# Splitting the second half of each expert block into two 32-slot matmuls on column tiles of their own

## The chip, the cores and the metric

The kernel runs on one core of a Trainium2 chip. The metric is the device time of one execution in microseconds (us), the median of the runs. TensorE (PE in the profile) multiplies, VectorE (DVE) and ScalarE (ACT) work elementwise, GpSimd (POOL) issues the gathers and scatters, SyncE (SP) issues the loads of weights. PEld is TensorE's loading of the stationary operand, which is shown apart from its matmuls.

## The reference, cut to what matters

Two transformer blocks follow each other, all in float32 on 1024 tokens of width 1024. Each ends in a mixture of experts. The first has 32 experts and 2 per token, the second 64 experts and 8 per token plus a shared one; an expert is two 1024x256 matrices and one 256x1024 matrix. Tokens are sorted by expert into blocks (128 slots in the reference), and each block goes through its expert:

```python
def block_ffn(args):
    xb, e = args
    return (jax.nn.silu(xb @ w_gate[e]) * (xb @ w_up[e])) @ w_down[e]

yb = lax.map(block_ffn, (xin, blk_e)).reshape(NB * MOE_BLOCK, D)
y_assign = yb[dest] * sw[:, None].astype(yb.dtype)
routed = jax.ops.segment_sum(y_assign, stok, num_segments=T)
```

The rest (projections, a gated recurrence, attention, chunked linear attention, pooling, norms, routers) is not touched by the change.

## The kernel before, in words

The program goes through its stages in order. The two stages that matter here are the two calls of `experts` (line 1719), for 32 and for 64 experts. They share one body.

Slots are padded to half blocks: each expert owns whole halves of 64 slots (`PART = P // 2`), and a step of the loop takes two neighbouring halves, 128 slots, which may belong to two different experts. `blk_e` holds for each step the expert of its first half and that of its second half. The number of steps is read at run time (`G.used`); steps beyond it are skipped.

TensorE's part is `step(i, ...)` (line 1886). In the order in which TensorE gets it, a step is:

- the gate and up product of block i: for each of the 8 chunks c of the contraction, one matmul for the first 64 slots (line 1894), whose stationary operand is the 128x64 piece of the turned tokens `x_t` and whose moving operand is 512 columns of the resident weights `w_gu` at a slot chosen by a register, and one matmul for the second 64 slots (line 1897), whose moving operand is the staged copy `st_gu`. The first writes partitions 0 to 63 of `gu_ps`, the second 64 to 127. So the two use different halves of the array's columns.
- `turn_rows(i + 1, ...)` (line 1880): eight transposes of the next block's tokens into `x_ps`, 128 wide.
- `finish(i)` (line 1909): the down product of the block before. For two column halves h and two chunks c there are again two matmuls, line 1919 for partitions 0 to 63 of `y_ps` from `w_dn`, line 1922 for partitions 64 to 127 from the staged copy `st_dn`.
- two transposes of `hid` into `h_ps` (line 1906), 128 wide.

A float32 matmul stands in the trace as two MATMUL records, each with a weight load of its own; a transpose as one. The program gives each matmul a width of its columns in the array by the rows that it writes: 128, 64 or 32.

Around it, DVE copies the second half's weights to `st_gu` (line 1964) and `st_dn` (line 1971), takes `x_ps` (line 1978) and `h_ps` (line 1980) out, and multiplies gate and up (line 1976). ACT does the silu (line 1944) and scales `y_ps` (line 1950). POOL gathers the next tokens and scatters the results (line 1848). SP loads each expert's 3 MB of weights into a ring of 5 slots (first call) or 4 slots (second call) as soon as the steps that read a slot's last expert are over. Nothing sorts this order at build time: it stands in the code, and the engines meet at semaphores.

One more place is read below: in `dispatch`, line 1543 makes `row_ps`, one row of 128 numbers, with a stationary operand of one column, which the program places in a 32-wide column tile at column 0. What stands before it on TensorE is 128 wide (line 1412), what follows is 64 wide (`tok_ps`, line 1551).

Of the kernel before, what the change touches and what calls it, by code (L numbers as in the profile page):

```python
# [25 lines left out]
P = 128  # L26
# [3 lines left out]
C = D // P  # L30
# [12 lines left out]
E2, GROUPS2, K2, TOPG2 = 64, 8, 8, 4  # L43
F_EXP = 256
PART = P // 2
NB1 = (S * K1 // PART + E1) // 2
NB2 = (S * K2 // PART + E2) // 2
HG_HEADS = 4
# [10 lines left out]
def start_at_one(eng, *sems):  # L59


    for sem in sems:
        eng.sem_inc(sem, 1)  # L63
# [1012 lines left out]
def merge(nc, A, G, rows_d, sum_d, logits, w_gate):  # L1076
# [6 lines left out]
    with ph.ctx:  # L1083
# [51 lines left out]
        def _(pe):  # L1135
# [21 lines left out]
            def route(t):  # L1157
# [4 lines left out]
                for kc in range(C):  # L1162
                    for half in range(2):
                        at = t * P + half * PART
                        last = nc.tensor.matmul(lps[half * PART:(half + 1) * PART, t, :], G.ya[:, kc, at:at + PART],
                                                w_route[:, kc, :], start=kc == 0, stop=kc == C - 1)
# [284 lines left out]
def dispatch(nc, G, K, E, NB, rows_d, sum_d, n, scores=None):  # L1451
# [5 lines left out]
    with ph.ctx:  # L1457
# [73 lines left out]
        def _(pe):  # L1531
# [13 lines left out]
            for t in range(T):  # L1545
                pe.wait_ge(hot, t + 1)
                pe.wait_ge(scaled, t + 1)
                for k in range(K):
                    for half in range(2):
                        hs = slice(half * PART, (half + 1) * PART)  # L1550
                        last = nc.tensor.matmul(tok_ps[hs], lo[:, t % 2, k, hs], hi[:, t % 2, k, :],
# [21 lines left out]
        def _(v):  # L1573
# [3 lines left out]
            st(d.tensor_scalar(spare[:], G.tok[:, 0:1], float(S + 1), None, ALU.add))  # L1577
            st(d.tensor_scalar(side[:], G.tok[:, 0:1], float(PART), float(n * (S + P)), ALU.is_ge, ALU.mult))
            for a in range(2):
# [139 lines left out]
def experts(nc, G, E, NB, W, rows_d, sum_d, loaded, stage, work, then=()):  # L1719
# [5 lines left out]
    FC = F_EXP // P  # L1725
    with ph.ctx:
# [8 lines left out]
        hid_t = ph.sb("hid_t", [P, FC, P])  # L1735


        st_gu = stage.rearrange("p t d -> p (t d)").rearrange("p (s g c n) -> p s g c n", s=2, g=2, c=C)
        work = work.rearrange("p t d -> p (t d)")
        st_dn = work[:, 0:FC * D].rearrange("p (c n) -> p c n", c=FC)  # L1740
        x_t = work[:, 2 * D:4 * D].rearrange("p (s c n) -> p s c n", s=2, c=C)
        y = work[:, 4 * D:6 * D].rearrange("p (s n) -> p s n", s=2)
        x_ps = ph.ps("x_ps", [P, C, P])
        gu_ps = ph.ps("gu_ps", [P, 2, 2, F_EXP])
        h_ps = ph.ps("h_ps", [P, BANK // P, P])[:, 0:FC, :]
        y_ps = ph.ps("y_ps", [P, D])
# [8 lines left out]
        def steps(eng, step, own=False):  # L1755

            n = eng.value_load(G.used, min_val=1, max_val=NB)
            for i in range(3):
                step(i, i % 2, 0)
            with eng.Fori(1, PAIRS) as j:  # L1760
                for u in range(2):
                    i = j * 2 + (1 + u)
                    with eng.If(i < n) if own else eng.If(i <= n):
                        step(i, (1 + u) % 2, j * 16)
            return n
# [112 lines left out]
        @block.tensor  # L1878
        def _(pe):
            def turn_rows(b, slot, landed):  # L1880
                pe.wait_ge(x_in[slot], landed)
                for c in range(C):
                    last = nc.tensor.transpose(x_ps[:, c, :], xb[:, slot, c:D:C], G.ident[:])  # L1883
                last.then_inc(x_turned, 1)

            def step(i, slot, rounds):
                first = isinstance(i, int) and i == 0
                e = pe.value_load(G.blk_e[0:1, 0, bass.ds(i, 1)], min_val=0, max_val=E - 1)
                pe.wait_ge(g_ready, e + 1)
                pe.wait_ge(g_staged, i + 1)  # L1890
                pe.wait_ge(x_ready, i + 1)
                ws = e % W
                for c in range(C):
                    nc.tensor.matmul(gu_ps[0:PART, slot], x_t[:, slot, c, 0:PART],  # L1894
                                     w_gu[:, bass.ds(ws, 1), :, c, :].rearrange("p o g n -> p (o g) n"),
                                     start=c == 0, stop=c == C - 1)
                    last = nc.tensor.matmul(gu_ps[PART:P, slot], x_t[:, slot, c, PART:P], st_gu[:, slot, :, c, :],  # L1897
                                            start=c == 0, stop=c == C - 1)
                last.then_inc(gu_ready, 1)

                turn_rows(i + 1, 1 - slot, 16 if first else rounds + 32)
                if not first:
                    finish(i)
                pe.wait_ge(hid_ready, i + 1)
                for c in range(FC):
                    last = nc.tensor.transpose(h_ps[:, c, :], hid[:, slot, c::FC], G.ident[:])  # L1906
                last.then_inc(h_turned, 1)

            def finish(i):
                e = pe.value_load(G.blk_e[0:1, 0, bass.ds(i - 1, 1)], min_val=0, max_val=E - 1)  # L1910
                pe.wait_ge(d_ready, e + 1)
                pe.wait_ge(d_staged, i)
                pe.wait_ge(h_ready, i)
                pe.wait_ge(y_taken, 1 + i - 1)
                ws = e % W
                for h in range(D // BANK):
                    cs = slice(h * BANK, (h + 1) * BANK)
                    for c in range(FC):
                        nc.tensor.matmul(y_ps[0:PART, cs], hid_t[:, c, 0:PART],  # L1919
                                         w_dn[:, bass.ds(ws, 1), c, cs].rearrange("p o n -> p (o n)"),  # L1920
                                         start=c == 0, stop=c == FC - 1)
                        last = nc.tensor.matmul(y_ps[PART:P, cs], hid_t[:, c, PART:P], st_dn[:, c, cs],  # L1922
                                                start=c == 0, stop=c == FC - 1)
                last.then_inc(y_ready, 1)

            start_at_one(pe, y_ready)
            turn_rows(0, 0, 16)
            n = steps(pe, step, True)

            pe.wait_ge(gu_ready, n)  # L1930
            pe.sem_inc(gu_ready, 1)
            pe.wait_ge(x_turned, n + 1)
            pe.sem_inc(x_turned, 1)
            finish(n)
            pe.wait_ge(y_ready, n + 1)
            pe.sem_inc(h_turned, 1)
# [799 lines left out]
def program(nc, A, out):  # L2736
# [9 lines left out]
    with ExitStack() as ctx:  # L2746
# [18 lines left out]
        with ExitStack() as moe:  # L2765
# [14 lines left out]
            route1(nc, A, G, logits[:])  # L2780
            dispatch(nc, G, K1, E1, NB1, rows1_d, sum_d, 1)
            experts(nc, G, E1, NB1, W1, rows1_d, sum_d, W1, first[:], second[:])

# [52 lines left out]
```

## Time and profile before

| | us |
|---|---|
| median of 2 runs (3454.85 to 3454.86) | 3454.86 |
| span of the profiled execution, first to last instruction | 3454.0 |
| TensorE busy in the span | 3156.8 |
| first call of `experts`, from its first to its last step's start | 308.0 |
| second call of `experts`, the same | 945.6 |

The profiled execution's span is 0.86 us short of the median of the runs; what lies around the span is that small. The profile has the execution on the one core that runs. TensorE's matmuls overlap, and the end of each is modelled by the profiler, so its starts, and the distance from one start to the next, are what can be read exactly.

### The profile page before, as it was taken

To read this page: it belongs to the slowest core of one execution; us is meant where nothing else is said; L and a number is where in the kernel's file an instruction comes from. 1 tells how busy PE (TensorE), PEld (TensorE's weight loads), DVE (VectorE), ACT (ScalarE), POOL (GpSimd) and SP (SyncE) were. 2 spreads that over 40 slices of the span, in tenths; PEclk is the share of its full clock that TensorE was granted. 3 is DMA by queue.
4 is the path that set the end of the run, shared out by engine and by line. 5 is a ranking of instruction groups with operands and counts; after the bars stand their busy time and mean duration, and the time that the engine had idled before them with its cause. 6 is when DMAs were issued, how large, how long until landed. Compare 5 with 4: busy or idle time off the path is not lost. (4 is left out here: it accounts for less than half of the span.)

```text
span 3454.0 us, 46196 instructions
## 1 busy us (share of the span) xinstructions
PE 3156.8 (91%) x14927; PEld 1544.3 (45%) x14928; DVE 1567.1 (45%) x2431; ACT 727.7 (21%) x1169; POOL 703.4 (20%) x917
## 2 busy tenths in 40 slices
PE   8999989987999996789969998988999999999992
PEld 4444445544665444333337773444333333333330
DVE  3322234446775123434456675344444444444444
ACT  2222223343543001011123330211011111111112
POOL 1000000000000000334510000000455545555552
PEclk9999999998999997899979998999999999999996
DMA  6201021124231124799740111221888998898885
GB/s 230 98 30 43 0 85 50 54 68 95 52 96 50 30 112 195 270 386 384 267 156 25 34 30 49 83 95 65 305 273 274 350 331 293 292 300 277 272 263 181
DMA packets 180326, 564.84 MB, mean 164 GB/s; under 512 B 18684, under 2 KB 93024, under 8 KB 143072
## 3 DMA queue, kind: packets, MB, share of 16 engines
q1 hardware_dynamic: 142864, 429.69, 32.9%
q0 software_dynamic: 34128, 127.45, 15.0%
q10 hardware_dynamic: 3240, 6.45, 0.5%
q8 instruction: 59, 0.97, 0.1%
q14 instruction: 35, 0.29, 0.0%
HBM read 460.27 MB, written 103.27 MB: 163 GB/s over the span
## 5 line engine op out<-in xcount | busy, mean ns | idle before, releaser
L1894 PE MATMUL gu_ps<-w_gu,second 128*64 x1648 | 741.2, 603 | 13.8 <-DVE second L1988 8.6
L1897 PE MATMUL gu_ps<-h,second 128*64 128x512 f32 x1648 | 741.2, 603 | 0.0
L1894 PEld LDWEIGHTS gu_ps<-w_gu,second 128*64 128x64 f32 x1648 | 220.1, 139 | 448.1 <-issue 436.5
L1919 PE MATMUL y_ps<-w_dn,hid_t 128*64 x824 | 379.1, 603 | 11.6 <-issue 8.7
L1922 PE MATMUL y_ps<-second,hid_t 128*64 128x512 f32 x824 | 379.1, 603 | 0.0
L1522 POOL COPY moe_idx<-moe_slot_tok 128x1 int32<-128x1 int32 x4 | 0.6, 183 | 1811.0 <-DVEq L1457 1225.0
L355 PE MATMUL front<-second,wcol 128*128 128x512 f32 x768 | 332.1, 595 | 4.8 <-ACTq L63 2.4
L1964 DVE COPY h<-w_gu 128x4096 f32 x109 | 249.6, 2290 | 96.2 <-SPq L1771 96.0
L1848 POOL DMA_INDIRECT token_sums<-second,idx_y x103 | 243.3, 2362 | 18.0 <-issue 16.9
L355 PEld LDWEIGHTS front<-second,wcol 128*128 128x128 f32 x768 | 146.4, 191 | 189.6 <-issue 189.6
L1897 PEld LDWEIGHTS gu_ps<-h,second 128*64 128x64 f32 x1648 | 220.1, 139 | 0.0
L1950 ACT ACTIVATE second<-y_ps,share 128x1024 f32<-128x1024 f32 x103 | 114.7, 1113 | 461.4 <-PE y_ps L1922 461.4
L1919 PEld LDWEIGHTS y_ps<-w_dn,hid_t 128*64 128x64 f32 x824 | 105.2, 138 | 203.3 <-issue 191.6
L1944 ACT ACTIVATE act_g<-gu_ps 128x256 f32<-128x256 f32 x105 | 40.2, 383 | 728.7 <-PE gu_ps L1897 723.0
L1843 POOL TENSOR_TENSOR idx_y<-moe_slot_tok,moe_side 128x1 int32<-128x1 int32 x103 | 81.2, 788 | 530.0 <-ACT second L1950 530.0
L1976 DVE TENSOR_TENSOR hid<-act_g,gu_ps 128x256 f32<-128x256 f32 x105 | 44.1, 420 | 282.2 <-ACT act_g L1944 282.1
L1980 DVE COPY hid_t<-h_ps 128x256 f32<-128x256 f32 x105 | 44.5, 424 | 279.0 <-PE h_ps L1906 271.1
L1971 DVE COPY second<-w_dn 128x2048 f32 x105 | 128.9, 1227 | 52.5 <-issue 52.3
L1883 PEld LDWEIGHTS x_ps<-ident,moe_xb 128*128 128x128 f32 x840 | 102.5, 193 | 104.7 <-issue 93.0
L1847 POOL TENSOR_TENSOR mark_y<-tok 128x1 f32<-128x1 f32 x103 | 143.3, 1391 | 21.9 <-DMA token_sums<-second,idx_y 11.4
L1883 PE MATMUL x_ps<-ident,moe_xb 128*128 128x128 f32 x840 | 122.9, 290 | 20.1 <-PEq L95 19.9
L1978 DVE COPY second<-x_ps 128x1024 f32<-128x1024 f32 x105 | 128.5, 1224 | 23.3 <-PE x_ps L1883 23.3
(453 smaller groups left out, 4780.1 us busy)
## 6 DMA issues: line engine op xcount, KB each, us to landing
w_gu<-in_w_gate_dram SPq DMA_DIRECT2D x96, 1024.0 KB, 12.8
w_gu<-in_w_up_dram SPq DMA_DIRECT2D x96, 1024.0 KB, 15.8
w_dn<-in_w_down_dram SPq DMA_DIRECT2D x96, 1024.0 KB, 10.5
wcol<-in_w_in_dram SPq DMA_DIRECT2D x12, 1024.0 KB, 5.4
qk_by_head<-stage SPq DMA_DIRECT2D x32, 384.0 KB, 3.7
qk<-qk_by_head SPq DMA_DIRECT2D x16, 768.0 KB
w_gu<-in_w_in_dram SPq DMA_DIRECT2D x20, 512.0 KB, 5.0
token_sums<-zero POOLq DMA_DIRECT2D x19, 512.0 KB, 12.6
```

Of the source, the lines that this page charges most:

```text
L355: last = nc.tensor.matmul(ps[:, slot, c, h * BANK:(h + 1) * BANK], wcol[:, k, kc, c * P:(c + 1) * P], G.u[:, kc, h * BANK:(h + 1) * BANK], ...
L1847: g.tensor_tensor(mark_y[:, slot:slot + 1], G.tok[:, 0:1], G.tok[:, 0:1], ALU.add).then_inc(idx_y_ready, 1)
L1848: g.indirect_dma_start(sum_d, bass.IndirectOffsetOnAxis(ap=idx_y[:, slot:slot + 1], axis=0), y[:, slot, :], None, compute_op=ALU.add).then ...
L1883: last = nc.tensor.transpose(x_ps[:, c, :], xb[:, slot, c:D:C], G.ident[:])
L1894: nc.tensor.matmul(gu_ps[0:PART, slot], x_t[:, slot, c, 0:PART], w_gu[:, bass.ds(ws, 1), :, c, :].rearrange("p o g n -> p (o g) n"), start ...
L1897: last = nc.tensor.matmul(gu_ps[PART:P, slot], x_t[:, slot, c, PART:P], st_gu[:, slot, :, c, :], start=c == 0, stop=c == C - 1)
L1919: nc.tensor.matmul(y_ps[0:PART, cs], hid_t[:, c, 0:PART], w_dn[:, bass.ds(ws, 1), c, cs].rearrange("p o n -> p (o n)"), start=c == 0, stop ...
L1922: last = nc.tensor.matmul(y_ps[PART:P, cs], hid_t[:, c, PART:P], st_dn[:, c, cs], start=c == 0, stop=c == FC - 1)
L1950: s.activation(y[:, 1 - slot, :], y_ps[:], ACT.Copy, scale=share[:, 1 - slot:2 - slot]).then_inc(y_taken, 1)
L1964: d.tensor_copy(st_gu[:, slot].rearrange("p g c n -> p (g c n)"), w_gu[:, bass.ds(e % W, 1)].rearrange("p o g c n -> p (o g c n)")).then_i ...
L1971: d.tensor_copy(st_dn.rearrange("p c n -> p (c n)"), w_dn[:, bass.ds(e % W, 1)].rearrange("p o c n -> p (o c n)")).then_inc(d_staged, 1)
L1978: d.tensor_copy(x_t[:, 1 - slot], x_ps[:]).then_inc(x_ready, 1)
```

## The change

The second half of each block, 64 slots, is no longer one matmul with a 64-column stationary operand but two with 32 columns each: slots 64 to 95 and slots 96 to 127. They write partitions 64 to 95 and 96 to 127, and each lies in a 32-wide column tile of its own. Their moving operand is the same staged copy, which is now streamed twice. The first half is as it was. Both products, lines 1894 to 1898 and 1919 to 1923, are changed in the same way. The semaphore increment stays on the last matmul.

```diff
+QUARTERS = (slice(PART, PART + 32), slice(PART + 32, P))
...
                     nc.tensor.matmul(gu_ps[0:PART, slot], x_t[:, slot, c, 0:PART],
                                      w_gu[:, bass.ds(ws, 1), :, c, :].rearrange("p o g n -> p (o g) n"),
                                      start=c == 0, stop=c == C - 1)
-                    last = nc.tensor.matmul(gu_ps[PART:P, slot], x_t[:, slot, c, PART:P], st_gu[:, slot, :, c, :],
-                                            start=c == 0, stop=c == C - 1)
+                    for q in QUARTERS:
+                        last = nc.tensor.matmul(gu_ps[q, slot], x_t[:, slot, c, q], st_gu[:, slot, :, c, :],
+                                                start=c == 0, stop=c == C - 1)
                 last.then_inc(gu_ready, 1)
...
-                        last = nc.tensor.matmul(y_ps[PART:P, cs], hid_t[:, c, PART:P], st_dn[:, c, cs],
-                                                start=c == 0, stop=c == FC - 1)
+                        for q in QUARTERS:
+                            last = nc.tensor.matmul(y_ps[q, cs], hid_t[:, c, q], st_dn[:, c, cs],
+                                                    start=c == 0, stop=c == FC - 1)
                 last.then_inc(y_ready, 1)
```

On TensorE, in the body of a step, from the end of `turn_rows` into the next step's gate and up product, the order before is this (the last numbers are the partitions and columns that a matmul writes; ISA and REGISTER_ALU rows work out the address of the expert's weights):

```order
L1883 MATMUL x_ps<-ident,moe_xb 128x128 x8
...
L1919 MATMUL y_ps<-w_dn,hid_t 64x512
L1922 MATMUL y_ps<-second,hid_t 64x512
L1919 ISA
...
L1906 MATMUL h_ps<-ident,hid 128x128 x2
...
L1894 MATMUL gu_ps<-w_gu,second 64x512
L1897 MATMUL gu_ps<-h,second 64x512
L1894 ISA
```

And this is the same piece of the changed kernel, whose lines are numbered one to three higher:

```order
L1884 MATMUL x_ps<-ident,moe_xb 128x128 x8
...
L1921 MATMUL y_ps<-w_dn,hid_t 64x512
L1925 MATMUL y_ps<-second,hid_t 32x512 x2
L1921 ISA
...
L1908 MATMUL h_ps<-ident,hid 128x128 x2
...
L1895 MATMUL gu_ps<-w_gu,second 64x512
L1899 MATMUL gu_ps<-h,second 32x512 x2
L1895 ISA
```

Nothing moves; in each place where a 64-partition matmul stood, two of 32 partitions stand behind each other, and widths of 64 and 32 now alternate where all were 64.

## Rows read from the trace of the kernel before

**Rows 1.** The page: TensorE in all; its busy tenths and clock in 40 slices.

```profile
PE 3156.8 (91%) x14927; PEld 1544.3 (45%) x14928; DVE 1567.1 (45%) x2431; ACT 727.7 (21%) x1169; POOL 703.4 (20%) x917
PE   8999989987999996789969998988999999999992
PEclk9999999998999997899979998999999999999996
```

**Rows 2.** Busy time of each engine by stretch: both calls of experts, one stall.

```profile
core 0: us, PE busy (x) PEld busy (x) DVE busy (x) ACT busy (x) POOL busy (x), PEclk, DMA share, GB/s
1402.20:1710.20 308.00, 286.14 (x1319) 106.20 (x1319) 127.72 (x135) 32.40 (x45) 130.24 (x174) 0.95 0.95 352
1499.80:1536.30 36.50, 27.20 (x118) 9.76 (x117) 11.21 (x12) 2.98 (x5) 10.50 (x16) 0.86 1.02 394
2423.80:3369.40 945.60, 944.12 (x4510) 354.18 (x4510) 438.41 (x465) 114.69 (x155) 493.49 (x611) 1.00 0.88 293
```

**Rows 3.** TensorE's groups over the whole span; L355 and L2135 are 128 wide.

```profile
L1894 PE MATMUL gu_ps<-w_gu,second 128*64 x1648 | 741.2, 603 | 13.8 <-DVE second L1988 8.6
L1897 PE MATMUL gu_ps<-h,second 128*64 128x512 f32 x1648 | 741.2, 603 | 0.0
L1919 PE MATMUL y_ps<-w_dn,hid_t 128*64 x824 | 379.1, 603 | 11.6 <-issue 8.7
L1922 PE MATMUL y_ps<-second,hid_t 128*64 128x512 f32 x824 | 379.1, 603 | 0.0
L355 PE MATMUL front<-second,wcol 128*128 128x512 f32 x768 | 332.1, 595 | 4.8 <-ACTq L63 2.4
L2135 PE MATMUL proj_ps<-w_gu,h 128*128 128x128 f32 x1024 | 115.0, 275 | 0.0
```

**Rows 4.** Timeline of TensorE, one step of the second call: start, duration.

```profile
3000.14 0.59 PE L1894 MATMUL gu_ps<-w_gu,second 128*64 x1
3000.15 0.59 PE L1897 MATMUL gu_ps<-h,second 128*64 128x512 f32 x1
3000.67 1.15 PE L1883 MATMUL x_ps<-ident,moe_xb 128*128 128x128 f32 x8
3001.75 0.64 PE L1919 MATMUL y_ps<-w_dn,hid_t 128*64 x1
3002.23 0.59 PE L1919 MATMUL y_ps<-w_dn,hid_t 128*64 x1
3002.66 0.59 PE L1919 MATMUL y_ps<-w_dn,hid_t 128*64 x1
...
3004.81 0.59 PE L1922 MATMUL y_ps<-second,hid_t 128*64 128x512 f32 x1
3005.34 0.50 PE L1906 MATMUL h_ps<-ident,hid 128*128 128x128 f32 x2
3005.77 0.64 PE L1894 MATMUL gu_ps<-w_gu,second 128*64 x1
3005.78 0.64 PE L1897 MATMUL gu_ps<-h,second 128*64 128x512 f32 x1
3006.25 0.59 PE L1894 MATMUL gu_ps<-w_gu,second 128*64 x1
...
3012.26 0.59 PE L1894 MATMUL gu_ps<-w_gu,second 128*64 x1
```

**Rows 5.** Timeline of its weight loads in that step, idle time before each in brackets.

```profile
3000.67 0.96 PEld L1883 LDWEIGHTS x_ps<-ident,moe_xb 128*128 128x128 f32 x8 [0.81 <-issue]
...
3002.24 0.14 PEld L1919 LDWEIGHTS y_ps<-w_dn,hid_t 128*64 128x64 f32 x1 [0.29 <-issue]
```

**Rows 6.** Timeline of TensorE in dispatch: 128 wide, then 32, then 64.

```profile
2350.23 1.02 PE L1412 MATMUL sh_ps<-h,w_gu 128*128 128x512 f32 x2
2351.18 0.60 PE L1543 MATMUL row_ps<-ident,be 128*1 128x128 f32 x4
2351.71 0.47 PE L1551 MATMUL tok_ps<-hi,lo 128*64 128x96 f32 x6
```

**Rows 7.** Whom TensorE waits for in the first call of experts.

```profile
PE h_ps L1906 <- DVE hid L1976: 17.6, 3, 8.2
PE gu_ps L1894 <- DVE second L1978: 4.0, 4, 1.2
```

**Rows 8.** Timeline of TensorE: 28 small 64-wide matmuls, alternating halves.

```profile
1852.40 1.03 PE L2154 MATMUL proj_ps<-w_gu 128*64 128x64 f32 x28
```

## The prediction

> **What bounds the kernel now.** I read the page first: TensorE is busy in 91% of the span, and in the last third, where the second call of `experts` runs, its tenths are all nines at a clock of nines [rows 1]. The table by stretch then says which engine limits the steps: from the first to the last step's start of the second call TensorE is busy 944.12 of 945.60 us, DVE 438.41, POOL 493.49, and the granted clock is 1.00, the level of 2.4 GHz [rows 2]. So a microsecond added on TensorE here is a microsecond of the kernel. The first call is nearly so: 286.14 of 308.00.
>
> The number of steps comes from the groups: 1648 records of line 1894, 16 per step (8 chunks, two records each), are 103 steps; 824 records of line 1919, 8 per step, say the same [rows 3]. The stretch of the second call holds 78 steps, so one takes 945.60 / 78 = 12.12 us; that of the first call holds 23, and 308.00 - 23 x 12.12 = 29.2 us of it are stalls.
>
> The timeline of a step shows what fills it [rows 4]. Lines 1894 and 1897 start 0.01 us apart, each pair 0.43 us after the pair before: from 3006.25 to 3012.26 there are 14 distances, 0.429 us each. A single 128-wide matmul of the same 512 columns has the same pitch: 332.1 us for 768 records, 0.432 us [rows 3]. So the time of a pair is the time to stream 512 columns (twice) past the array, and the second half rides beside the first for nothing. This riding beside is all that the change can spoil, and there is nothing it can shorten: no stream gets fewer columns, and the 64-column weight loads (0.14 us) already lie under the 0.43 us [rows 5].
>
> **What the trace says of widths.** Each step already changes width four times. Line 1922's last pair starts at 3004.81 and the 128-wide `h_ps` at 3005.34; the last pair of the gate product starts at 3000.14 and 3000.15, `x_ps` at 3000.67 [rows 4]. That is 0.52 to 0.53 us where the pitch is 0.43: a change of width costs 0.09 us. Behind a change, the second record comes 0.48 us after the first (3001.75 to 3002.23, 3005.77 to 3006.25), not 0.43: another 0.05 us, the weight load that can no longer be hidden. A 32-wide tile is met once with its neighbours: `row_ps` starts 0.95 us after the two records of line 1412 began, that is 0.43 + 0.52; its four records take 0.60 us and a record of this size 0.275 [rows 3], so the last starts at 2351.51 and the pitch is 0.11; `tok_ps`, 64 wide, starts at 2351.71, 0.20 us on [rows 6]. So 32 to 64 is a change of width too, at the same 0.09 us, and behind the change into the one-column operand no second load shows.
>
> Why does the change of width cost anything? In a run of one width the next weights are loaded while the current matmul streams, though it uses the very same columns: the loader starts on line 1919's next weights at 3002.24, as soon as a matmul began at 3002.23, for one that starts at 3002.66 [rows 4, 5]. The load for `x_ps` doesn't: the loader idles 0.81 us and starts at 3000.67 together with its matmul [rows 5]. Columns in use are not what holds it back, since they do not in the other case; the new width is. I conclude that TensorE finishes what streams at one width before it begins another, and that disjoint columns won't help. That last step is an inference: every change of width in this trace is between tiles that share columns.
>
> The Trainium skill (TensorEngine Tiling (Array Packing), Tiling Modes, Key Properties) says that "Changing tiling mode (not just tile) drains the TensorE", and lists 128x64 and 128x32 as different modes. The 0.09 us at each change agree with it; by this rule the sum is the one below, and if only shared columns counted, it would be nothing.
>
> **The change part by part.** In each chunk the order becomes 64 wide, 32 wide, 32 wide, 64 wide. If widths don't overlap, the two 32-wide matmuls run beside each other, as the two 64-wide ones do now, but behind the 64-wide one. For a step:
>
> - Gate and up, 8 chunks. Before, 16 pitches of 0.429 us. Now 32: + 6.86 us. Changes of width inside: 8 into 32 and 7 back, 15 x 0.09 = 1.35 us (the one into the product and the one out of it exist today). Exposed second loads: 7 behind a change into 64 at 0.05, and 8 behind a change into 32; for these the bounds are 0 (one column) and 0.05 (64 columns), and I take 0.02, between them: 0.35 + 0.16 = 0.51 us. Sum 8.72 us.
> - Down, 4 pairs: 8 more pitches, 3.43 us; 4 + 3 changes, 0.63 us; loads 3 x 0.05 + 4 x 0.02 = 0.23 us. Sum 4.29 us.
>
> Together 13.01 us per step, 25.1 instead of 12.12, and over 103 steps + 1340 us.
>
> Against this the stalls of the first call shrink. They lie where DMA is at its limit: 394 GB/s in the stretch with the longest one, 352 over the whole call [rows 2]. The waits that stand in the list (17.6 us at `h_ps`, 4.0 at `gu_ps` [rows 7]) end with DVE; I read them as the same thing one link on, a copy or product that came late because weights had. The 108 MB of these 308 us would be spread over 23 x 25.1 = 577 us, 188 GB/s, so I take all 29.2 us back; at worst none. DVE (5.6 us a step), POOL (6.3) and ACT (1.5) have twice the time they had and hide as now. The instruction stream is no limit: 28 small records are through in 1.03 us, under 0.04 us each [rows 8], and a chunk has six matmul records in 1.9 us. Everything outside the two calls stays.
>
> Sum: 3454.0 + 1340 - 29 + 0.9 around the span = 4766 us, against a median before of 3454.86.
>
> **Bounds of the unknown costs.** At least, a change between disjoint columns costs the serial stream but no gap: 103 x 24 pitches x 0.429 = 1060 us, so 4486. At most, the two records of a matmul stand apart and the width changes between each of them: 4 x 0.52 in place of 0.86 us per pair, + 1.22 us x 12 x 103 = 1510 us, so 4936. A drain between disjoint columns somewhat dearer than the 0.09 us would add 22 x 103 = 2266 times its excess: 0.02 us more are 45 us.
>
> **Rivals.**
>
> 1. All three run beside each other (not slower). Place: the 32-wide tiles at columns 64 and 96 share none with the 64-wide one, so if TensorE keeps its books per column group and not per width, each chunk remains two pitches of 0.43 us. Price: the third stream starts 0.01 us after the second, which shows only at the end of a product, 2 x 0.01 x 103 = 2 us: 3457 us. For it: two 64-wide tiles do just this, at 0.01 us distance, and all the changes of width in the trace share columns. Against it: the held-back load in [rows 5], where shared columns alone hold nothing back. It decides as soon as the pitch of line 1895 in the new trace is 0.43 us. The Trainium skill (TensorE: Matmul & The Clock Gate, Part 3: Packing small matmuls) measured three column tiles at 2.38 times the throughput of one, which speaks for three streams of one width beside each other; it would give this rival's time.
> 2. They run beside each other but the third stream costs: reading three float32 streams at the rate of two would make each pitch 1.5 times as long. 24 pitches x 0.215 x 103 = 530 us, so 3454.9 + 530 - 29 = 3956. For it: nothing in the trace has three streams. Against it: from one stream to two the pitch does not grow at all (0.432, 0.429) [rows 3, 4].
> 3. The change of width falls between the records of a matmul: 4936, worked out above. For it: the first records of both halves start together, ahead of either's second record [rows 4], as they would if the records alternated in the stream of instructions. Against it: they would also do so if each column tile has a queue of its own.
> 4. That the change doesn't do what it says: the order of the built program has the 32-partition pairs in every place, so it does.
>
> **How the numbers follow.** The forecast (streams in series, a price at each change) gets 0.68, the same without the gaps 0.05, rival 3 0.08: these 0.81 lie between 4480 and 5000, which is my range. Rival 1 gets 0.15, of which 0.01 is for a gain over 2% that no mechanism here explains, and rival 2 gets 0.04. Two per cent, 69 us, is about what a measurement of this kernel can tell from no change. So: faster 0.01, same 0.14, slower 0.68 + 0.05 + 0.08 + 0.04 = 0.85.
>
> **What the new profile would show.** Right: line 1895 has 1648 records and line 1899 3296; within a chunk line 1899's two tiles start 0.01 us apart, but about 0.52 us after the last record of line 1895; a step of the second call takes 25.1 us; the first call's stalls are gone; TensorE's clock stays at its upper level. Wrong: all three start together (rival 1), the pitch is 0.64 (rival 2), or the lines alternate record by record (rival 3). A gap other than 0.09 us at a change, or a load into 32 columns that shows more than 0.02 us, would move the sum by a few per cent and leave the mechanism.

## The result, and the profile after

The changed kernel takes 4786.53 us (4785.01 to 4788.05, 2 runs) against 3454.86: a ratio of 1.385, 95% interval 1.382 to 1.388. The forecast was 4766 us; the loss of 1332 us was forecast as 1311.

TensorE's part of the page of the changed kernel, which answers to [rows 1]:

```profile
PE 4512.8 (94%) x17399; PEld 1619.7 (34%) x17400; DVE 1567.7 (33%) x2431; ACT 727.4 (15%) x1169; POOL 719.0 (15%) x917
PEclk9999998999979999989999999999999999999997
```

TensorE has 1356 us more of busy time; DVE and ACT have what they had, POOL 16 us more. The two calls of `experts`, from the first to the last step's start, by the table of busy time by stretch ([rows 2] before):

```profile
1406.10:1984.50 578.40, 577.15 (x1863) 120.82 (x1863) 128.34 (x135) 32.42 (x45) 141.41 (x174) 1.00 0.56 188
2713.60:4686.60 1973.00, 1971.78 (x6373) 413.21 (x6373) 438.51 (x465) 114.68 (x155) 498.15 (x611) 1.00 0.45 140
```

The second call's 78 steps take 1973.0 us where they took 945.6, 25.29 each for 12.12. The first call's 23 take 578.4 where they took 308.0, 25.15 each: no stall is left in it (TensorE is busy in 577.15 us, DMA moves 188 GB/s instead of 352). The two differences, 1027.4 and 270.4 us, are 1298 of the 1332; of the other 34, some 26 are the two steps that the stretches leave out, at 13.2 us each.

TensorE's groups, [rows 3] before:

```profile
L1895 PE MATMUL gu_ps<-w_gu,second 128*64 x1648 | 886.0, 619 | 10.2 <-DVE second L1991 7.8
L1899 PE MATMUL gu_ps<-h,second 128*32 128x512 f32 x3296 | 868.7, 606 | 0.0
L1921 PE MATMUL y_ps<-w_dn,hid_t 128*64 x824 | 444.4, 621 | 9.1 <-issue 6.5
L1925 PE MATMUL y_ps<-second,hid_t 128*32 128x512 f32 x1648 | 435.1, 607 | 0.0
```

Before, lines 1894 and 1897 were each busy in 741.2 us, and it was the same 741.2, as they ran beside each other. Now 886.0 and 868.7 nearly add up: 1.07 and 1.05 us a chunk, in a period of 1.99, as the modelled ends reach a little into what follows. How they lie, in the timeline of one chunk (TensorE, then its weight loads), [rows 4] and [rows 5] before:

```profile
3602.33 1.07 PE L1895 MATMUL gu_ps<-w_gu,second 128*64 x2
3603.34 1.05 PE L1899 MATMUL gu_ps<-h,second 128*32 128x512 f32 x4
3604.32 1.07 PE L1895 MATMUL gu_ps<-w_gu,second 128*64 x2
```

```profile
3603.33 0.14 PEld L1899 LDWEIGHTS gu_ps<-h,second 128*32 128x32 f32 x4 [0.81 <-issue]
3604.32 0.19 PEld L1895 LDWEIGHTS gu_ps<-w_gu,second 128*64 128x64 f32 x2 [0.84 <-issue]
```

First both records of the 64-wide matmul, then the four records of the two 32-wide ones, merged here in 1.05 us, so beside each other; then the next chunk. The chunk's period is 3604.32 - 3602.33 = 1.99 us where it was 0.86. The loader idles 0.81 and 0.84 us and starts with the matmul of the new width, as it did for `x_ps` before.

Narrower windows part the merged records, and give the starts of one whole chunk:

```profile
3602.81 0.59 PE L1895 MATMUL gu_ps<-w_gu,second 128*64 x1
3603.34 0.62 PE L1899 MATMUL gu_ps<-h,second 128*32 128x512 f32 x2
3603.79 0.60 PE L1899 MATMUL gu_ps<-h,second 128*32 128x512 f32 x2
3604.32 0.64 PE L1895 MATMUL gu_ps<-w_gu,second 128*64 x1
```

From 3602.33 on the distances are 0.48, 0.53, 0.45 and 0.53 us, where the pitch (the distance from one start to the next within one width) is 0.43. So the loads that can't be hidden show 0.05 us at 64 columns and 0.02 at 32, and each change of width costs 0.10.

### The profile page after: what moved, and what is told of

Same layout as the page of the kernel before. It is cut to its first block and busy times, and to the rows that moved or that the text cites. A ratio compares the mean times of both kernels' runs of the same rounds, so it can differ in the third digit from the quotient of the medians.

```text
span 4786.4 us, 51140 instructions
## 1 busy us (share of the span) xinstructions
PE 4512.8 (94%) x17399; PEld 1619.7 (34%) x17400; DVE 1567.7 (33%) x2431; ACT 727.4 (15%) x1169; POOL 719.0 (15%) x917
## 5 line engine op out<-in xcount | busy, mean ns | idle before, releaser
L1895 PE MATMUL gu_ps<-w_gu,second 128*64 x1648 | 886.0, 619 | 10.2 <-DVE second L1991 7.8
L1899 PE MATMUL gu_ps<-h,second 128*32 128x512 f32 x3296 | 868.7, 606 | 0.0
L1921 PE MATMUL y_ps<-w_dn,hid_t 128*64 x824 | 444.4, 621 | 9.1 <-issue 6.5
L1925 PE MATMUL y_ps<-second,hid_t 128*32 128x512 f32 x1648 | 435.1, 607 | 0.0
L1895 PEld LDWEIGHTS gu_ps<-w_gu,second 128*64 128x64 f32 x1648 | 157.8, 135 | 629.5 <-issue 617.6
L1899 PEld LDWEIGHTS gu_ps<-h,second 128*32 128x32 f32 x3296 | 118.8, 108 | 670.9 <-issue 670.9
L1921 PEld LDWEIGHTS y_ps<-w_dn,hid_t 128*64 128x64 f32 x824 | 79.0, 135 | 282.4 <-issue 270.2
L1925 PEld LDWEIGHTS y_ps<-second,hid_t 128*32 128x32 f32 x1648 | 59.5, 108 | 336.7 <-issue 336.7
L1848 POOL TENSOR_TENSOR mark_y<-tok 128x1 f32<-128x1 f32 x103 | 166.7, 1619 | 12.3 <-POOL idx_y L1844 8.0
```

The lines of the kernel that those rows point to most:

```text
L1848: g.tensor_tensor(mark_y[:, slot:slot + 1], G.tok[:, 0:1], G.tok[:, 0:1], ALU.add).then_inc(idx_y_ready, 1)
L1899: last = nc.tensor.matmul(gu_ps[q, slot], x_t[:, slot, c, q], st_gu[:, slot, :, c, :], start=c == 0, stop=c == C - 1)
L1921: nc.tensor.matmul(y_ps[0:PART, cs], hid_t[:, c, 0:PART], w_dn[:, bass.ds(ws, 1), c, cs].rearrange("p o n -> p (o n)"), start=c == 0, stop ...
L1925: last = nc.tensor.matmul(y_ps[q, cs], hid_t[:, c, q], st_dn[:, c, cs], start=c == 0, stop=c == FC - 1)
```

## The experiments

The first four start from the changed kernel, and their cuts show what is altered in it.

### All matmuls 32 wide

In both products the first half is cut too: a 32-wide tile at column 0, three more behind it.

```diff
-QUARTERS = (slice(PART, PART + 32), slice(PART + 32, P))
+QUARTERS = (slice(32, PART), slice(PART, PART + 32), slice(PART + 32, P))
-                    nc.tensor.matmul(gu_ps[0:PART, slot], x_t[:, slot, c, 0:PART],
+                    nc.tensor.matmul(gu_ps[0:32, slot], x_t[:, slot, c, 0:32],
-                        nc.tensor.matmul(y_ps[0:PART, cs], hid_t[:, c, 0:PART],
+                        nc.tensor.matmul(y_ps[0:32, cs], hid_t[:, c, 0:32],
```

> All matmuls of both products 32 wide, on four column tiles (the tile at column 32 reads the staged weights, so slots 32 to 63 go through the second half's expert: other numbers, the same work). Theory, a change of width makes TensorE finish first: one width, so all four streams start within 0.03 us of each other, pitch 0.43 us, step of the second call 12.1 us, time 3445 to 3460 us. Rival, more than two streams do not run beside each other: streams in series in two pairs, pitch 0.86, about 4490 us or more. Rival, reading limits three or four float32 streams: pitch up to 0.86 us with all starting together, 3950 to 4490 us.

Measured: 3473.3 us against 3457.0 for the kernel before on the same chip, ratio 1.005 (1.003 to 1.007). One is from line 1895 and three from line 1899. Timeline of TensorE:

```profile
3000.08 0.59 PE L1895 MATMUL gu_ps<-w_gu,second 128*32 x1
3000.09 0.60 PE L1899 MATMUL gu_ps<-h,second 128*32 128x512 f32 x3
3000.51 0.59 PE L1895 MATMUL gu_ps<-w_gu,second 128*32 x1
3000.52 0.60 PE L1899 MATMUL gu_ps<-h,second 128*32 128x512 f32 x3
```

and by stretch, the second call:

```profile
2426.00:3381.50 955.50, 954.32 (x8346) 330.67 (x8348) 444.19 (x471) 116.39 (x157) 502.60 (x619) 1.00 0.88 291
```

All four start within 0.02 us, the pitch is 0.43. The stretch now holds 79 steps, 955.5 / 79 = 12.09 us each, 0.03 less than before. One step more is put down to the experiment itself, whose altered numbers in the first block can send tokens to other experts of the second. It explains 12 of the 16 us by which the kernel is slower, and most of what it lies above the 3445 to 3460 expected; 4 us stay unexplained. What follows: neither the number of streams, up to four, nor the width of 32, nor streaming the same staged copy three times costs anything here.

### Two streams of different width

```diff
-                    for q in QUARTERS:
+                    for q in QUARTERS if c == 0 else QUARTERS[:1]:
                         last = nc.tensor.matmul(gu_ps[q, slot], x_t[:, slot, c, q], st_gu[:, slot, :, c, :],
-                                                start=c == 0, stop=c == C - 1)
+                                                start=c == 0, stop=q is QUARTERS[1] or c == C - 1)
```

and the same in the down product.

> As the changed kernel, but the last quarter (slots 96 to 127) is multiplied for the first chunk of each product alone, so its sums lack the other chunks; in 7 of 8 and 1 of 2 chunks there are two streams, 64 and 32 wide, on columns that they do not share. Theory, a change of width drains: the partner's absence gives nothing back, chunk period 1.98 us, time 4775 to 4790 us. Rival, three streams are what is too many: only 1 + 2 chunks of 12 per step still pay 1.13 us, 3455 + 103 x 3.4 - 29 = 3775 us.

Measured: 4780.23 us, one run, inside the 4775 to 4790 expected. Timeline:

```profile
3603.19 1.07 PE L1895 MATMUL gu_ps<-w_gu,second 128*64 x2
3604.19 1.04 PE L1899 MATMUL gu_ps<-h,second 128*32 128x512 f32 x2
3605.17 1.07 PE L1895 MATMUL gu_ps<-w_gu,second 128*64 x2
```

One 64-wide stream and one 32-wide stream, on columns 0 to 63 and 64 to 95, still run one after the other with a period of 1.98 us. Together with the first experiment this leaves the mixture of widths as the cause, and it shows the step of the prediction that was an inference: that the columns are not shared doesn't help.

### Widths grouped

All chunks of the first half first, then all of the second: the 8-chunk loop is split in two, and so is the down product's.

```diff
                 for c in range(C):
                     nc.tensor.matmul(gu_ps[0:PART, slot], x_t[:, slot, c, 0:PART],
                                      w_gu[:, bass.ds(ws, 1), :, c, :].rearrange("p o g n -> p (o g) n"),
                                      start=c == 0, stop=c == C - 1)
+                for c in range(C):
                     for q in QUARTERS:
```

> As the changed kernel, but all 64-wide matmuls of a product come first and all 32-wide ones behind them: 1 change of width inside a product where there were 15 and 7. Theory: the streams stay in series (32 and 16 pitches of 0.43), 14 + 6 changes go, a pair of them costs 1.985 - 1.716 = 0.27 us, so 10 x 0.27 = 2.7 us less per step, 25.35 to 22.65, time 4786 - 278 = 4509 us. Rival, the price is not in the changes but in streaming more (a slower stream or a wait within each chunk): 4786 us. Rival, an order with long runs lets the two widths overlap through deeper queues: well under 4400 us.

Measured: 4518.2 us (4517.2 to 4519.2), ratio 1.307 (1.304 to 1.310) to the kernel before; 4509 was expected. By stretch, the second call:

```profile
2652.00:4416.20 1764.20, 1762.99 (x6373) 547.09 (x6373) 438.60 (x465) 114.90 (x155) 497.98 (x611) 1.00 0.51 157
```

1764.2 / 78 = 22.62 us a step. So 20 changes of width less are worth 25.29 - 22.62 = 2.67 us, 0.134 us each with the load that each exposes. This splits the loss: of the 13.2 us by which a step grew, 24 x 0.429 = 10.3 are streams in series and 22 x 0.134 = 2.9 the changes. With eight chunks of one width in a row, too, the streams stay in series.

### The change in the gate and up product alone

```diff
-                        for q in QUARTERS:
-                            last = nc.tensor.matmul(y_ps[q, cs], hid_t[:, c, q], st_dn[:, c, cs],
-                                                    start=c == 0, stop=c == FC - 1)
+                        last = nc.tensor.matmul(y_ps[PART:P, cs], hid_t[:, c, PART:P], st_dn[:, c, cs],
+                                                start=c == 0, stop=c == FC - 1)
```

> The change in the gate and up product alone, the down product as before. Theory: per step 8 x (1.985 - 0.858) - 0.13 = 8.9 us more, step 21.0 us, time 3455 + 103 x 8.9 - 29 = 4342 us; the down product's share is then the other 4.35 us x 103 = 445. A rival in which the cost lies in something that both share once (the step's order, one wait) would not split as 2 to 1 by the number of chunks.

Measured: 4342.8 us (4341.8 to 4343.9) against 3457.0, ratio 1.256 (1.254 to 1.259); 4342 was expected. The down product's part is thus 4786.5 - 4342.8 = 444 us, the gate and up product's 886 plus the 29 that the stalls gave back. That is 2.06 to 1 for 8 and 4 pairs: the loss goes with their number.

### Fewer changes of width: the transposes together

The last three experiments start from the kernel before, without 32-wide tiles. If a change costs 0.09 us and a load, the kernel before pays for four in each step and could have two.

```diff
                 turn_rows(i + 1, 1 - slot, 16 if first else rounds + 32)
+                pe.wait_ge(hid_ready, i + 1)
                 if not first:
-                    finish(i)
-                pe.wait_ge(hid_ready, i + 1)
+                    pe.wait_ge(h_ready, i)
                 for c in range(FC):
                     last = nc.tensor.transpose(h_ps[:, c, :], hid[:, slot, c::FC], G.ident[:])
                 last.then_inc(h_turned, 1)
-
-            def finish(i):
+                if not first:
+                    finish(i, 1 - slot)
+
+            def finish(i, held):
```

`hid_t` has two buffers here, and `finish` is told which one holds the block before.

> From the kernel before (no quarters): the two transposes of hid stand right behind the eight of the next tokens, ahead of the down product, with hid_t in two buffers. So a step has two changes of width, not four. Theory, each change costs its 0.09 us and an exposed load of 0.1 (into 128) or 0.05 (into 64): 2 x 0.09 + 0.15 = 0.33 us less per step, less the little that the transposes now wait for hid (0.0 to 0.1 us), so 11.8 to 11.9 us per step and 3420 to 3430 us. Rival, a change between 64 and 128 costs nothing that is not hidden by the semaphores at the same places: 3455 us. Rival, the wait for hid is longer than the row of before lets one think: over 3455 us.

Measured: 3566.5 us against 3457.3, ratio 1.032 (1.031 to 1.034), where 3420 to 3430 was expected: a miss. Timeline of TensorE:

```profile
3009.33 1.16 PE L1883 MATMUL x_ps<-ident,moe_xb 128*128 128x128 f32 x8
3010.34 0.50 PE L1906 MATMUL h_ps<-ident,hid 128*128 128x128 f32 x2
3012.48 0.64 PE L1921 MATMUL y_ps<-w_dn,hid_t 128*64 x1 [1.64 <-DVE hid_t L1984]
```

The transposes run on without a pause, so the wait for `hid` costs next to nothing; the second rival has its time (over 3455 us) but not its mechanism. Behind them TensorE idles 1.64 us. The profile puts that down to DVE's copy to `hid_t`. Yet by the code the down product needs only the copy of the block before. What is queued ahead of it is the read of that block's expert number, which now stands behind the wait for `hid`. Its row, from the view of that line (shortest, median, longest in ns), over the whole run and in the step shown:

```profile
L1912 PEldq TENSOR_LOAD <-moe_blk_e x103: 298/882/1264, 1423.4 to 3498.2; - x103
L1912 PEldq TENSOR_LOAD <-moe_blk_e x1: 1236/1236/1236, 3010.4 to 3010.4; - x1
```

In this step the read starts at 3010.4, just behind the wait, and lasts until nearly 3011.7; the down product comes 0.8 us after it, at 3012.48.

### The same with the read ahead of the wait

```diff
                 turn_rows(i + 1, 1 - slot, 16 if first else rounds + 32)
-                if not first:
-                    finish(i)
+                ws = None if first else ready(i)
                 pe.wait_ge(hid_ready, i + 1)
                 for c in range(FC):
                     last = nc.tensor.transpose(h_ps[:, c, :], hid[:, slot, c::FC], G.ident[:])
                 last.then_inc(h_turned, 1)
-
-            def finish(i):
+                if not first:
+                    finish(ws, 1 - slot)
+
+            def ready(i):
                 e = pe.value_load(G.blk_e[0:1, 0, bass.ds(i - 1, 1)], min_val=0, max_val=E - 1)
                 pe.wait_ge(d_ready, e + 1)
...
                 pe.wait_ge(h_ready, i)
                 pe.wait_ge(y_taken, 1 + i - 1)
-                ws = e % W
+                return e % W
+
+            def finish(ws, held):
```

The cut is against the kernel before. The read and the four waits of the down product stand ahead of the wait for `hid`.

> As e6_turns_together, but TensorE reads the down product's expert number and waits for its inputs ahead of the wait for hid. In e6 that read took 1.24 us behind the wait for hid, and the down product began 1.92 us after the last transpose instead of 0.31. Theory, that was all that hid the gain: two changes of width fewer give 2 x 0.09 and 0.15 us of exposed loads, step 11.8 us, ratio 0.990 to the kernel before (about 3423 us against 3457). Rival, DVE's order (the copy of h_ps behind that of x_ps) is what e6 waited for: the step stays over 12.3 us, ratio 1.02 or more.

Measured: 3450.4 us against 3457.9, ratio 0.998 (0.997 to 0.999). That is neither the 0.990 of the theory nor the rival's 1.02. Timeline and, by stretch, the two calls:

```profile
3010.88 1.15 PE L1883 MATMUL x_ps<-ident,moe_xb 128*128 128x128 f32 x8
3011.98 0.48 PE L1905 MATMUL h_ps<-ident,hid 128*128 128x128 f32 x2
3012.39 0.64 PE L1922 MATMUL y_ps<-w_dn,hid_t 128*64 x1
```

```profile
1405.60:1712.80 307.20, 284.14 (x1319) 108.21 (x1320) 126.26 (x137) 32.24 (x44) 111.08 (x174) 0.95 0.96 353
2429.50:3363.20 933.70, 931.40 (x4510) 361.53 (x4512) 431.84 (x467) 114.55 (x154) 432.98 (x611) 1.00 0.88 296
```

The down product begins 0.41 us after `h_ps`; DVE's order is as in the run before, so DVE was not what was waited for there. In this step the read starts before `x_ps` does, and is short:

```profile
L1911 PEldq TENSOR_LOAD <-moe_blk_e x1: 312/312/312, 3008.8 to 3008.8; - x1
```

The waits moved with the read, so the experiment alone doesn't part the two. The row of the run before says more: the read filled 1.24 us there, and the 0.8 us from its end to the down product are found again in the next experiment, whose idle time the profile puts down to no engine. So nothing shows that a wait behind the read was open. The step of the second call is 933.7 / 78 = 11.97 us, 0.15 less, not 0.33: `h_ps` starts 3011.98 - 3010.88 = 1.10 us after `x_ps` and the down product 0.41 us later, 1.51 in all, where ten transposes in one run would take ten pitches of 0.11, one exposed load of 0.10 and one change of 0.09, 1.29. So 0.2 us of the 0.33 were lost there; I put them down to the wait for `hid` and the loads behind it. In the first call DMA is the limit (353 GB/s), and 0.8 us is all that a faster step gains. This is the one version that is faster than the kernel before, by 0.2%: clear of the noise, but far below the 2% that would count as a gain.

### No change of width in a step

```diff
-                    last = nc.tensor.transpose(x_ps[:, c, :], xb[:, slot, c:D:C], G.ident[:])
+                    for half in range(2):
+                        hs = slice(half * PART, (half + 1) * PART)
+                        src = slice(c + half * PART * C, c + (half + 1) * PART * C - C + 1, C)
+                        last = nc.tensor.matmul(x_ps[hs, c, :], xb[:, slot, src], G.ident[:], start=True, stop=True)
```

and the same for `h_ps`. Width is not all that changes: a plain float32 matmul is two records where a transpose is one.

> From the kernel before: each 128-wide transpose becomes two 64-wide plain matmuls with the identity (two records each), so no change of width is left in a step. Theory: the pitch from the gate product into x_ps and out of each group is that of the stream, 0.43 and 0.11, with no 0.09 and no exposed load; the doubled records cost 8 and 2 pitches of 0.11. x_ps stretch 0.43 + 16 x 0.109 = 2.17 for 1.60 us, h_ps stretch 0.43 + 4 x 0.109 = 0.87 for 0.95, loads 2 x 0.05 less: step 12.5 us, about 3495 us, ratio 1.011. Rival, the gaps belong to the change of the kind of work or to semaphores there, not of the width: they stay, and the step is 12.9 us, 3535 us.

Measured: 3585.6 us against 3457.9, ratio 1.037 (1.036 to 1.039): above both forecasts. Timeline:

```profile
3009.62 0.59 PE L1897 MATMUL gu_ps<-w_gu,second 128*64 x1
3009.64 0.59 PE L1900 MATMUL gu_ps<-h,second 128*64 128x512 f32 x1
3010.05 2.11 PE L1886 MATMUL x_ps<-ident,moe_xb 128*64 128x128 f32 x32
3012.98 0.64 PE L1925 MATMUL y_ps<-w_dn,hid_t 128*64 x1 [0.82 <-issue]
```

and by stretch, the second call:

```profile
2431.80:3496.90 1065.10, 1003.66 (x6850) 469.89 (x6852) 438.59 (x465) 114.80 (x155) 499.47 (x613) 1.00 0.79 260
```

On the way in the theory holds: 3009.62 to 3010.05 is the bare pitch of 0.43, where the 128-wide transposes came after 0.52. At `h_ps`, a few microseconds on, it holds on both sides:

```profile
3016.03 0.59 PE L1925 MATMUL y_ps<-w_dn,hid_t 128*64 x1
...
3016.46 0.61 PE L1912 MATMUL h_ps<-ident,hid 128*64 128x128 f32 x8
3016.90 0.59 PE L1897 MATMUL gu_ps<-w_gu,second 128*64 x1
...
3017.32 0.59 PE L1897 MATMUL gu_ps<-w_gu,second 128*64 x1
```

It is 0.43 us into it, 0.44 for its four pairs of records, which is four pitches of 0.11, and 0.42 to the next record: no gap and no exposed load, with the semaphores where they were. The stretch takes the 0.87 us forecast.

The kind of work did change with the width here, so this experiment can't part the two. The kernel before can. In another stage it goes from 128-wide matmuls (line 2505) to 128-wide transposes (line 2484) and back, and elsewhere from the transposes to 64-wide matmuls (line 2495):

```profile
2186.30 1.02 PE L2505 MATMUL ps<-w_gu,w_dn 128*128 128x512 f32 x2
2187.16 1.04 PE L2484 MATMUL tp<-ident,second 128*128 128x128 f32 x8
2188.03 1.45 PE L2505 MATMUL ps<-w_gu,w_dn 128*128 128x512 f32 x3
...
2201.77 1.04 PE L2484 MATMUL tp<-ident,second 128*128 128x128 f32 x8
2202.74 0.45 PE L2495 MATMUL lps<-w_route,h 128*64 128x64 f32 x8
```

From 2186.30 to 2187.16 are two bare pitches of 0.43, and the eight transposes take 0.87 us, eight bare pitches. Only where the width changes do they take 0.97. So the gap of 0.10 us belongs to the width and not to the kind of work.

The way out of `x_ps` is spoilt by 0.82 us of idle time for which no engine is named. The read of the expert number again takes long there, over the whole run and in this step:

```profile
L1916 PEldq TENSOR_LOAD <-moe_blk_e x103: 297/1243/1409, 1428.2 to 3518.4; - x103
L1916 PEldq TENSOR_LOAD <-moe_blk_e x1: 1252/1252/1252, 3010.9 to 3010.9; - x1
```

It ends at about 3012.2, and the down product starts 0.8 us later, as in the experiment with the transposes together. From `x_ps` to the down product the step has 2.93 us where the forecast had 16 pitches, 1.74. These 1.19 us more are, to 0.03, the difference between the 12.5 us forecast for a step and the 1065.1 / 78 = 13.66 measured.

## Why the prediction was right, point by point

- **What bounds it.** As read: TensorE is busy in 1971.78 of 1973.0 us of the second call, and all of the loss is there and in the first.
- **Serial streams.** Put at 24 pitches of 0.43 us a step, 10.3 us. Confirmed by the timeline, and by the two experiments that part width from number: four streams of one width cost nothing, two of different width pay in full. Before these two runs the step to disjoint columns was an inference, as the prediction says.
- **The price of a change.** 22 changes were put at 0.09 us and loads at 0.05 and 0.02, 2.7 us a step; from the step's growth they are 13.2 - 10.3 = 2.9, and the grouped order has them at 0.134 us each with the load, against 2.7 / 22 = 0.123 forecast. Each was mis-sized by 0.01 us, and it is the gap that was, not the load: the starts of one chunk give 0.10 us for a change, and loads of 0.05 and 0.02 as put. The rows of before had shown 0.52 and 0.53 against 0.43, which is 0.09 to 0.10, and I took 0.09. 2266 such changes make 20 to 25 us, about the 20 us by which the forecast was short.
- **The stalls.** All 29 us were to come back. The 23 steps of the first call take 25.15 us each, not more than those of the second, so they did. The granted clock is 1.00 in both calls.
- **Where the width changes.** Between matmuls and not between the records of one (rival 3, 4936 us): the timeline has the 64-wide records in a pair.
- **Rivals 1, 2 and 4.** The first two (3457 and 3956 us) fall with the period of 1.99 us; the fourth falls with the 1648 and 3296 records of lines 1895 and 1899. The Trainium skill (TensorE: Matmul & The Clock Gate, Part 3: Packing small matmuls) reports 2.38-fold throughput for three column tiles of one width, 32. The first experiment agrees in kind for such tiles: four streams keep the pitch of one. The Trainium skill's rule (TensorEngine Tiling (Array Packing), Tiling Modes, Key Properties) is that a change of tiling mode drains the engine. The runs here agree: mixing 64 and 32 costs the whole overlap, and 0.134 us a change with its load.
- **What came later and missed.** The price of a change was right to 0.01 us and still did not predict a gain: two fewer gave 0.15 us a step, not 0.33, and only once a read was moved. A step without any change was forecast at 12.5 us and took 13.66.

## What to carry to other kernels

In this kernel matmuls on different columns of the array ran beside each other only when their tiles had the same width. Only 64 and 32 columns were mixed, in float32; other widths and types were not tried. So before cutting one of a set, cut all of them or none: four 32-wide streams cost what two 64-wide ones do. A change of width is worth 0.13 us here with its load, and grouping the widths saved 268 us of the changed kernel's time, so look where widths alternate in a hot loop. When an instruction is moved behind a wait, count what the sequencer (the part of an engine that reads its program and issues the work) has to do behind it, not the matmuls alone: here the read of a number from memory, and 0.8 us from its end to the first matmul.

## What the runs showed that was not expected

TensorE's read of the down product's expert number from memory took 0.30 us at the median in the kernel before and in the version with the read ahead of the wait. It took 0.88 and 1.24 us in the two versions where it fell behind the wait or behind 32 small matmuls:

```profile
L1910 PEldq TENSOR_LOAD <-moe_blk_e x103: 297/303/964, 1418.8 to 3388.3; - x103
L1911 PEldq TENSOR_LOAD <-moe_blk_e x103: 296/303/1287, 1421.7 to 3382.7; - x103
```

Why it is about four times as long there was not tried and stays open. The order of the code alone is not the reason: in the version with one width the same read took 0.33 us at the median in the first call of `experts` and 1.25 in the second. What runs beside it in the second call may be; in the step shown the read covers the whole of POOL's gather, 1.00 us from 3011.05. And a wait that the profile puts down to an engine (DVE, 1.64 us) can be the sequencer's own.
